# Products of ones between the products of the first four key tiles of a diffusion trunk layer

### What is the reference?

```
h = rmsnorm(x, norm1) * (1 + scale1) + shift1
q_a, kv_a, k_r, u = split(h @ w_in)          # 256, 128, 32, 512 columns
q = (rmsnorm(q_a, q_norm) @ w_qb)             # 8 heads x (64 + 32)
ckv, k_rope = rmsnorm(kv_a, kv_norm), rope(k_r)
attn = softmax(q . [k_nope, k_rope] * scale) @ v   # keys: 1024 latent + 128 cached, or 128 context
pooled = pool_mix(u, w_pool, pool_scale)
x = x + gate1 * (concat(attn, pooled) @ w_o)
h2 = rmsnorm(x, norm2) * (1 + scale2) + shift2
x = x + gate2 * (square(relu(h2 @ w1)) @ w2)
y = rmsnorm(x, final_norm)
```

### What was edited?

Ahead of the product of chunk c in key tile i, for i below 4, a product of the 128x128 tile of ones with itself is issued where c is a multiple of 2^i: 8 in tile 0, 4 in tile 1, 2 in tile 2 and 1 in tile 3, so 15 in all. They go to bank 6, as those of `warm` do, and wait for nothing.

```diff
@@ kv_tile(i) of the TensorE program
                 for c in range(DC):
                     if i == 0 and c == DC // 2:
                         pe.wait_ge(wg_lat, 2)
+                    if i < 4 and c % (1 << i) == 0:
+                        mm(bank[6][:, 0:P], ones[:, :], ones[:, :], start=True, stop=True)
                     op = mm(kv_out(i), x[:, t, c, :], wg_kv[:, kind_of(t), c, :], start=c == 0, stop=c == DC - 1, skip_group_check=True)
                 op.then_inc(kv_filled, 1)
```

### Where does the old version spend its time?

One profiled execution on the slowest core, in us unless ns is written; L12 is line 12 of the kernel. 1 busy time (PEld: TensorE's weight loads), 2 busy tenths in 40 slices (PEclk: granted clock), 3 DMA queues, 4 the chain that ended last, 5 costly groups with the idle time before them and its releaser, 6 DMA issues.

```text
span 325.1 us, 5528 instructions; the slowest of 8 cores (321.3 to 325.1 us)
## 1 busy us (share of the span) xinstructions
PE 314.9 (97%) x2228; PEld 275.4 (85%) x2228; DVE 137.3 (42%) x332; ACT 70.4 (22%) x192; POOL 28.8 (9%) x64
## 2 busy tenths in 40 slices
PE   8799999999999999999999999999999999999993
PEld 7469987798977764467699999999999999999992
DVE  3035382265866316996242324234324314411152
ACT  1126151152500311124300221111111111111142
POOL 0000101064482000001000100000000000000000
PEclk9979888688888868888888889999999999999995
DMA  6999999997038654569454099999999999999202
GB/s 182 302 329 346 326 347 277 289 333 244 3 91 237 184 180 150 194 178 299 171 139 131 0 280 344 293 305 332 276 323 305 314 319 306 320 294 324 70 3 73
DMA packets 24274, 76.52 MB, mean 235 GB/s; under 512 B 3112, under 2 KB 6456, under 8 KB 23992
## 3 DMA queue, kind: packets, MB, share of 16 engines
q1 hardware_dynamic: 23960, 75.87, 73.5%
q10 hardware_dynamic: 288, 0.30, 0.3%
HBM read 75.47 MB, written 0.68 MB: 234 GB/s over the span
## 4 chain that ended last, share of the span: by engine, by line
PE 53%; issue 40%; DMA 3%; DVE 1%; SPq 1%; POOLq 0%; POOL 0%; DVEq 0%
PE bank L1021 6%; PE bank L1185 6%; PE bank L962 6%; PE bank L1115 4%; DMA ring<-in_w_ada 3%; PE bank L1254 3%; PE bank L1244 3%; PE bank L983 2%; PE bank L1177 2%; PE bank L1158 2%; PE bank L1069 2%; PE bank L1180 2%; PE bank L1092 2%; PE bank L1179 2%; PE bank L1178 2%
## 5 line engine op out<-in xcount | busy, mean ns | idle before, releaser
L1276 PE MATMUL bank<-w_qu_then_tokens,ring 128*128 128x146 f32 x512 | 70.1, 290 | 0.0
L1276 PEld LDWEIGHTS bank<-w_qu_then_tokens,ring 128*128 128x128 f32 x512 | 66.7, 192 | 0.0
L1244 PE MATMUL bank<-wg_kv_then_sums,ring 128*128 128x144 f32 x480 | 63.7, 286 | 0.0
L1244 PEld LDWEIGHTS bank<-wg_kv_then_sums,ring 128*128 128x128 f32 x480 | 60.8, 190 | 0.0
L925 DVE TENSOR_TENSOR q_sq_then_scaled<-bank,rope_q_then_root 128x146 f32<-128x146 f32 x32 | 9.8, 309 | 80.2 <-PE bank L1276 72.6
L597 ACT ACTIVATE sq_then_relu<-q_sq_then_scaled 128x128 f32<-128x128 f32 x64 | 19.1, 347 | 104.4 <-DVE q_sq_then_scaled L925 104.4
L962 PE MATMUL bank<-ring,silu 128*32 128x256 f32 x256 | 22.4, 446 | 2.1 <-DMA ring<-in_w_ada 2.0
L562 ACT ACTIVATE x_then_p<-bank 128x512 f32<-128x512 f32 x18 | 10.7, 597 | 56.5 <-PE bank L1180 56.5
L1185 PE MATMUL bank<-x_then_p,keys 128*128 128x512 f32 x36 | 22.3, 718 | 0.0
L1021 PE MATMUL bank<-wg_kv_then_sums,x_then_p 128*128 128x160 f32 x128 | 21.8, 332 | 0.0
L1021 PEld LDWEIGHTS bank<-wg_kv_then_sums,x_then_p 128*128 128x128 f32 x128 | 20.3, 214 | 0.0
(11 more groups left out here) (180 smaller groups left out, 381.9 us busy)
## 6 DMA issues: line engine op xcount, KB each, us to landing
ring<-in_w SPq DMA_DIRECT2D x64, 512.0 KB, 6.3
ring<-in_w_ada SPq DMA_DIRECT2D x32, 512.0 KB, 13.0
ring<-in_w_gate SPq DMA_DIRECT2D x16, 512.0 KB, 4.9
x_then_p<-in_x SPq DMA_DIRECT2D x9, 512.0 KB, 17.3
ring<-in_w_o SPq DMA_DIRECT2D x8, 512.0 KB, 10.0
w_qu_then_tokens<-in_w_u SPq DMA_DIRECT2D x2, 1024.0 KB, 17.5
w_qu_then_tokens<-in_w_q SPq DMA_DIRECT2D x1, 1024.0 KB, 21.0
w_qb_then_gain<-in_w_qb SPq DMA_DIRECT2D x1, 1024.0 KB, 7.4
```

Of the source, the lines that this page charges most:

```text
L1244: op = mm(acc(i, d), w[:, d * P:(d + 1) * P], moving, start=first and any(held[0] == d for _, held in ACC[i]), stop=False, skip_group_chec ...
L1276: op = mm(bank[HIDDEN[f % 4]][:, 0:NS], w[:, c * P:(c + 1) * P], h2[:, c, :], start=c == 0, stop=c == DC - 1)
```

### What were the times without the change?

| | |
|---|---|
| time, median of 2 runs | 327.29 us (326.68 to 327.9) |
| profiled execution | 326.99 us, span 325.1 us on its slowest core (core 4) |
| spans of the 8 cores | 321.3 to 325.1 us |
| TensorE matmul, busy | 314.9 us, 97% of the span |
| TensorE weight load, busy | 275.4 us, 85% |
| VectorE, ScalarE, GpSimd, busy | 42%, 22%, 9% |
| HBM traffic | 76.5 MB, mean 235 GB/s |
| mean granted TensorE clock, core 4 | 0.881 of full speed |

### Did it help?

The edit saved 3.9% of the run time.

The changed kernel took 313.85 us, median of 11 executions (311.77 to 317.14). The kernel before took 326.48 us in the same comparison, median of 10 (311.99 to 355.59). The ratio is 0.9608, with a 95% interval of 0.955 to 0.9667: faster by 4%. The kernel before doesn't behave alike in every execution: eight lay between 325.6 and 328.0 us, one took 312.0 and one 355.6 us.

What follows compares the result with a forecast made beforehand. The prediction took TensorE to bound the kernel where the change acts, from 24 to 50 us. It summed 327.3 + 3.7 for the ones - 0.5 for a later clock fall = 330.5 us, between 304 and 334 us.

Steps and rivals of the forecast that it cites:

- TensorE is the bound and the ones are paid in full: Key tiles: TensorE is busy without a gap from 24 to 50 us, so 15 added products cost 3.7 us.
- I expect the fall to come later rather than not at all: Clock after the key tiles begin: a fall later by 5 us returns 1 us, or nothing if its end moves too.
- the rival: From the key tiles on: gradual start keeps the clock at 1.00 for good, about 304 us; chance 0.28 for faster by over 2%.
- gradual start: At 24 us: ones among the dense key products replace their sudden start, which might be what lowers the clock to 0.81.
- the sum: Whole kernel: 327.3 + 3.7 for the ones - 0.5 for a later clock fall = 330.5 us.
- Both dies must escape: Whole kernel: the slowest core sets the time, so both dies must keep their clock, making about 304 us less likely.
- a current that the later stage does not draw: Slow stretch to about 190 us: possible cause of the 0.81 clock, as the dense MLP runs at 1.00.
- the likeliest case: Whole kernel: 330.5 us, within 2% of before, chance 0.66.
- The price of the rival: Stretch at 0.81: 163 us shrink by 31 us, less 3.7 us for ones and some microseconds for transfers, about 304 us.
- the lost part: If the clock stays at 1.00: some microseconds of the 31 us go to transfers filling the DMA engines until 80 us.

### Why was the prediction wrong, point by point?

**The main cause.** The kernel is faster because the granted TensorE clock no longer falls from 1.00 to 0.81 of full speed at the start of the key tiles. Before, it fell 4 to 8 us after they began, depending on the core, and stayed there to about 190 us. In an execution of the unchanged kernel where one die fell and the other did not, the fall cost 323.0 - 306.2 = 16.8 us. The ones cost about 3.1 us. The difference, 13.7 us, is about the 12.6 us measured (326.48 to 313.85 us). By the times of whole executions of the unchanged kernel on one chip the fall cost less, 324.9 - 311.1 = 13.8 us, which would leave 10.7 us.

**TensorE is the bound and the ones are paid in full: right.** The forecast took 3.7 us, 0.24 us each. They took 0.22 us each; the key stage grew from 31.6 to 34.7 us at the same clock. On a chip where the unchanged kernel kept its clock in 8 of 13 executions (311.1 us, median of those 8), 15 ones in a block gave 314.4 us and 8 ones in the first tile 312.8 us. Against an execution that keeps its clock anyway they are a loss; the mean of all 13 executions, 316.4 us, is still above both.

**"I expect the fall to come later rather than not at all": this step failed.** The forecast argued from dense products behind the fourth tile and from further starts of dense work after 60 us. Both are there on core 1 of the changed kernel, at a clock of 1.00: TensorE is busy for 16.2 of the 18 us from 42 to 60 us, and for 0.35 us from 73 to 74 us and then all of the time to 79 us. In 17 of the 18 executions of the changed kernel whose clocks were recorded no core's mean clock was below 0.965. What was written down as the rival, that the gradual start keeps the clock at 1.00 for good, happened in its outcome: on core 1 of the traced execution the clock stayed at 1.00 from the key tiles to 306 us, but for the dip from 137 to 142 us. So the forecast had the direction wrong too, 3.2 us longer against 12.6 us shorter. The trace before had hinted at it: on core 4 the clock came back at 192 us, some 6 us into the MLP, and was 1.00 from 195 to 315 us, with TensorE busy without a gap. So in those 120 us dense products did not lower it. The prediction said so and then let dense products lower it all the same. It also took the clock to be at 1.00 up to 28 us; in the same trace it was at 0.50 on core 4 from 17 to 19 us, which the sum doesn't use.

**"Both dies must escape": the unit was wrong.** This was the reason for calling the rival less likely. The clock fell by pairs of cores, 0 and 1, 2 and 3, 4 and 5, 6 and 7, in all 49 fallen executions of the experiments, and in 31 of them one pair of a die fell without the other. The unchanged kernel shows it too: in one of its executions cores 6 and 7 had 0.885 and 0.888, and cores 4 and 5 of their die 0.976 and 0.982. So four pairs must escape, and with ones in or just ahead of tiles 0 to 3 all four did in 42 of the 44 executions whose clocks were recorded.

**What prevents the fall: the reason given was half right.** The forecast offered a gradual start. That is not needed: all 15 ones in one block ahead of the key tiles, which then start as suddenly as ever, kept the clock in 10 of 10 executions, at 313.0 us on a chip where the unchanged kernel fell in 11 of 11 beside it. The data are what is needed. With fifteen products of real data at the very places of the ones the kernel fell in 6 of 6 executions (328.7 us), and with fifteen of real data in the block in 8 of 8 (330.3 us). Time matters too: the same ones between tiles 4 to 7, behind the moment of the fall, left 5 of 6 fallen. So a few microseconds of products of ones, at or just ahead of the start of the dense real products, kept the clock up in those 42 of 44 executions. That they do so because they draw less current than real data, and that a current sets the clock at all, were suppositions of the author, in the forecast ("a current that the later stage does not draw") as in the theories: no trace shows a current. How many it takes, and of which data, stays open: 8 ones in the first tile kept the clock in 10 of 10 on one chip, and the order 1, 2, 4, 8 fell once in 6. Whether a pause of TensorE of the same length would do as well was not run.

**The range held, the likeliest case did not.** 313.85 us lies between 304 and 334 us, but it was forecast as 330.5 us, within 2% of before, with a chance of 0.28 for faster. It held because it reached down to the rival's 304 us, not because the expected course came near. One later execution of the changed kernel took 355.7 us: die 0 fell in it, and two of its cores had 0.81 in the mean of the whole span, so their clock most likely never came back. One of the kernel before took 355.6 us, and nothing but its time is known.

**The price of the rival was mis-sized.** It took 163 us x 0.19 = 31 us for the clock's return; 16.8 us came. The products sped up (16 records of key products took 2.76 us on core 4, at 0.81, and 2.28 us on core 0, at 1.00, of the unchanged kernel's execution with both), but TensorE began to wait. In the stage of the latent scores 54.1 us became 48.1 us, where the clock alone would have given 54.1 x 0.19 = 10.3 us. VectorE's products for the gates (L710) are now the bound in part of it, as the chain of waits of core 1 of the changed kernel shows:

```profile
129.87 1.24 DVE w_qu_then_tokens L710 x2
131.10 0.02 issue
...
132.39 1.24 DVE w_qu_then_tokens L710 x2
...
136.07 0.69 DVE mod_rows L647
136.81 1.87 PE bank L983 x8
```

The same waits in the view of who waited for whom, for TensorE over the whole span (us in total, times, longest):

```profile
PE bank L962 <- DMA ring<-in_w_ada: 2.8, 3, 1.4
PE bank L983 <- DVE mod_rows L647: 2.4, 1, 2.4
```

VectorE's work there takes the same time at both clocks. In the execution of the unchanged kernel with both, these are its first gate product and the copy of the rows behind them, on a core at 1.00 and then on one at 0.81:

```profile
113.40 1.22 DVE L710 SCALAR_TENSOR_TENSOR w_qu_then_tokens<-ring,w_kv_then_q 128x1024 f32<-128x1024 f32 x1
132.02 0.68 DVE L647 COPY mod_rows<-bank 128x512 f32<-128x512 f32 x1
...
122.47 1.22 DVE L710 SCALAR_TENSOR_TENSOR w_qu_then_tokens<-ring,w_kv_then_q 128x1024 f32<-128x1024 f32 x1
141.09 0.68 DVE L647 COPY mod_rows<-bank 128x512 f32<-128x512 f32 x1
```

Both stretches last 18.6 us, and VectorE has no gap in either. At 0.81 TensorE's own products fill that time (it is busy for all of the 14 us from 128 to 142 us). At 1.00 it is done sooner and idles for 2.4 us until the rows are copied. Behind that the granted clock is at 0.50 from 137 to 142 us on core 1 of the changed kernel:

```profile
134.00:138.00 4.00, 1.59 (x10) 1.50 (x9) 3.93 (x7) 0.00 (x0) 0.00 (x0) 0.76 1.01 319
138.00:142.00 4.00, 4.00 (x10) 2.68 (x10) 3.90 (x9) 0.60 (x1) 0.00 (x0) 0.50 1.09 306
```

This dip is no price of the higher clock. The core at 0.81 has it too, from 144 to 147 us, at the same score products (0.63 us each in both dips, 0.43 us behind the dip on the core at 0.81) and with TensorE busy throughout, and 0.50 from 114 to 116 us besides:

```profile
145.00:146.00 1.00, 1.00 (x3) 0.49 (x2) 0.96 (x3) 0.50 (x1) 0.00 (x0) 0.50 0.99 365
```

The key stage gave 35.1 - 31.6 = 3.5 us and the query stage 29.2 - 26.1 = 3.1 us at 1.00, where the clock alone would have given 30.5 x 0.19 = 5.8 us (from the fall at 27.0 us on) and 29.2 x 0.19 = 5.5 us. The forecast had put the lost part down to transfers. In the execution of the unchanged kernel with both clocks, TensorE's waits for transfers were 1.0 us on a core at 0.81 and 2.7 us on one at 1.00, those for VectorE 2.6 and 8.0 us (sums of the listed waits): mostly VectorE. These added waits are 7.1 us; what else is missing from 31 us is not accounted for.

### What carries over to other kernels?

Read the granted clock of every core, stage by stage, before pricing a change in instructions: 3 us of added work was repaid five times over by a clock that did not fall. Where the clock falls to 0.81 just behind the start of dense products, try a few microseconds of products of ones at or ahead of that start, and compare with the same products of real data. Judge it by the share of executions that fall, counted by pairs of cores, and not by a median, and repeat on several chips: where the clock falls in fewer than about one execution in five, the ones cost more than they return (an estimate, 3.1 us paid against 13.8 us saved). Then look for the engine that becomes the bound at the higher clock.

### What did the runs show of the hardware that was not expected?

The fall is a matter of chance and of the chip: the unchanged kernel fell in 5 of 13 executions on one chip and in 11 of 11 on another, and within one execution on one die and not on the other (0.976 against 0.891). Its unit is the pair of cores: 0 and 1, 2 and 3, 4 and 5, 6 and 7 fell together in all 49 fallen executions of the experiments, and 31 of them had a die with one pair fallen. Products of ones kept it away: with 15 in a block or 8 in the first tile none of 80 pairs fell. Products of real data at the same places brought it on, in 11 of 24 pairs where the unchanged kernel beside them had 6 of 52. In the traces of fallen executions the clock came back at 189 to 192 us, some 160 us after the fall, amid dense products, and was 1.00 from 195 to 290 us on every core. In one execution of the changed kernel two cores had a mean of 0.81 over the whole span, so there it seems to have stayed to the end.
